# Start of a two-layer encoder kernel: the first transposes wait for the identity alone, and TensorE runs 20 products of zeros around them in place of 4

### What is the reference?

```python
for l in range(DEPTH):
    xn = rms_norm(x, norm_g[l])
    proj = xn @ w_in[l]
    (a_q, a_kv, a_kr, ...) = jnp.split(proj, split_at, axis=-1)
    ...
    x = x + jnp.sum(gates * branch, axis=2) @ w_out[l]
return rms_norm(x, final_norm_g)
```

### What was edited?

The semaphore of the two loads is split: the identity keeps `ident_in`, the norm's weights signal `gains_in`, which only VectorE's multiplication of row 0 waits for. The products of zeros go from 3 to 14 ahead of the first row's transposes, and from 1 to 6 behind them. An unused table (`fold`) and its signal are taken out, and one semaphore of the second stage serves both layers with a running count.

```diff
-                    idle_products(3)
-                    pe.wait_ge(ident_in, 32)
+                    idle_products(14)
+                    pe.wait_ge(ident_in, 16)
                     x_transposes(l, 0)
-                    idle_products(1)
+                    idle_products(6)
...
-                    pe.wait_ge(setup_done, FOLD)
...
             inc(act.dma_start(ident[:, :], c_ident), ident_in, 16)
-            inc(act.dma_start(gcol[:, 0:KC], norm_g[0:1].rearrange("a (k p) -> p (a k)", p=P)), ident_in, 16)
+            inc(act.dma_start(gcol[:, 0:KC], norm_g[0:1].rearrange("a (k p) -> p (a k)", p=P)), gains_in, 16)
...
-                dve.wait_ge(ident_in, 32)
+                dve.wait_ge(gains_in, 16)
                 dve.wait_ge(row0_half, HALF_TURNED)
...
-                if s == 6:
-                    dve.wait_ge(ident_in, 32)
-                    dve.tensor_tensor(fold[:, :], ident[:, 0:HD], ident[:, HD:2 * HD], ALU.add).then_inc(setup_done, 1)
...
-                                        inc(act.activation(ak_high[0:QA, :, toks], bank, ACT.Copy), ak_set[l])
+                                        inc(act.activation(ak_high[0:QA, :, toks], bank, ACT.Copy), ak_set)
...
-                                dve.wait_ge(ak_set[l], i + 1)
+                                dve.wait_ge(ak_set, l * ST + i + 1)
```

More of the change, by code:

```diff
@@ L225, in build @@
         ident = sb("ident", [P, P])
-        fold = sb("fold", [P, HD])
         gcol = sb("gcol", [P, KC + 3])
@@ L297, in build @@
         setup_done = sem("setup_done")
-        HALFPOW, IDLE, MASKED_ROWS, FOLD = 1, 2, 6, 7
+        HALFPOW, IDLE, MASKED_ROWS = 1, 2, 6
         ROW_KINDS = (2, 3, 0, 1)
@@ L338, in build @@
         aq_set = each_layer("aq_set")
-        ak_set = each_layer("ak_set")
+        ak_set = sem("ak_set")
+        gains_in = sem("gains_in")
         stack_high = each_layer("stack_high")
```

### Where does the old version spend its time?

How to read it: one execution, slowest core, us unless ns; L and a number is a source line. 1 busy time by engine, 2 the same in 40 slices (tenths; PEclk the granted TensorE clock), 3 DMA queues, 4 the chain that set the end, 5 groups by cost and what they waited for, 6 DMA issues and landing times.

```text
span 2661.4 us, 36328 instructions
## 1 busy us (share of the span) xinstructions
PE 2612.6 (98%) x13644; PEld 2197.4 (83%) x13644; DVE 1295.8 (49%) x2731; ACT 1081.5 (41%) x2206; POOL 1011.5 (38%) x730
## 2 busy tenths in 40 slices
PE   9999999999999999999999999999999999999998
PEld 7788887888888888888887888788888888888887
DVE  5683468622444365533346825595234443655323
ACT  4594118602444525511226921294024444354111
POOL 3373426433433242233324734363343352412332
PEclk9999999999999999999999999999999999999999
DMA  6001110021121231112420011100211114111122
GB/s 197 16 9 38 50 36 21 2 71 41 44 55 44 63 100 31 40 40 68 141 64 10 9 48 48 41 8 21 60 43 44 48 44 113 48 40 31 50 107 91
DMA packets 201416, 138.02 MB, mean 52 GB/s; under 512 B 20968, under 2 KB 187496, under 8 KB 201208
## 3 DMA queue, kind: packets, MB, share of 16 engines
q1 hardware_dynamic: 186236, 129.14, 17.1%
q10 hardware_dynamic: 15008, 6.56, 0.9%
HBM read 120.77 MB, written 19.10 MB: 53 GB/s over the span
## 4 chain that ended last, share of the span: by engine, by line
PE 87%; ACT 7%; DVE 4%; issue 1%; POOL 1%; DMA 1%; ACTq 0%; POOLq 0%; DVEq 0%; SPq 0%
PE ps L985 25%; PE ps L948 10%; PE ps L950 10%; PE ps L949 10%; PE ps L1189 4%; PE ps L1051 3%; PE ps L1053 3%; PE ps L1052 3%; PE ps L1250 2%; PE ps L1162 2%; PE ps L1163 2%; PE ps L1174 2%; PE ps L1212 2%; ACT prob L1604 2%; ACT pt_slots L1749 1%
## 5 line engine op out<-in xcount | busy, mean ns | idle before, releaser
L2487 POOL CAST wh<-wraw 128x1024 fp32r<-128x1024 f32 (+3 forms) x148 | 166.4, 1124 | 1324.7 <-PE ps L985 633.1
L948 PE MATMUL ps<-xh,wh 128*128 128x512 f32 x1072 | 420.2, 392 | 2.2 <-ACT pt_split L1835 2.2
L950 PE MATMUL ps<-xh,wl 128*128 128x512 f32 x1072 | 417.5, 389 | 0.0
L949 PE MATMUL ps<-xl,wh 128*128 128x512 f32 x1072 | 417.1, 389 | 0.0
L2489 POOL TENSOR_TENSOR wl<-wraw,wh 128x1024 fp32r<-128x1024 f32 (+3 forms) x148 | 389.8, 2634 | 11.9
L985 PE MATMUL ps<-xh,wh 128*128 128x512 f32 x912 | 373.1, 409 | 2.6 <-DVE yl L2088 1.1
L985 PE MATMUL ps<-xh,wl 128*128 128x512 f32 x912 | 363.4, 399 | 0.0
L985 PE MATMUL ps<-xl,wh 128*128 128x512 f32 x912 | 362.7, 398 | 0.0
L1659 ACT ACTIVATE gs<-ps 128x512 f32<-128x512 f32 x96 | 57.0, 598 | 521.0 <-PE ps L950 517.7
L948 PEld LDWEIGHTS ps<-xh,wh 128*128 128x128 f32 x1072 | 201.3, 188 | 43.8 <-ACT pt_split L1835 3.0
L950 PEld LDWEIGHTS ps<-xh,wl 128*128 128x128 f32 x1072 | 201.2, 188 | 42.2
(11 more groups left out here) (310 smaller groups left out, 5337.9 us busy)
## 6 DMA issues: line engine op xcount, KB each, us to landing
wraw<-in_w_in_dram SPq DMA_DIRECT2D x128, 512.0 KB, 3.9
acc<-in_x_dram SPq DMA_DIRECT2D x16, 512.0 KB, 7.5
wraw<-in_w_branch_dram SPq DMA_DIRECT2D x64, 128.0 KB, 4.0
wraw<-in_w_out_dram SPq DMA_DIRECT2D x16, 512.0 KB, 3.6
dil_out<-cst ACTq DMA_DIRECT2D x96, 66.0 KB, 1.6
toep<-toep_row SPq DMA_DIRECT2D x16, 256.0 KB
xres<-acc SPq DMA_DIRECT2D x8, 512.0 KB, 2.6
acc<-xres SPq DMA_DIRECT2D x8, 512.0 KB, 7.6
```

Source lines behind the costliest of these rows:

```text
L948: pe.matmul(dst, ah, bh, start=i == 0, stop=False)
L949: pe.matmul(dst, ah, bl, start=False, stop=False)
L950: last = pe.matmul(dst, al, bh, start=False, stop=i == len(ks) - 1)
L2487: inc(pool.tensor_copy(high, raw), w_hi[l])
```

### How fast was the old version?

| what | us |
|---|---|
| median of 3 runs | 2663.66 |
| profiled execution, its own time | 2663.23 |
| its span | 2661.4 |
| TensorE busy (98% of the span) | 2612.6 |
| identity: from issue to landing (median of the one issue) | 4.1 |
| gcol: from issue to landing | 8.3 |
| longest wait of TensorE between 22 and 400 us | 1.7 |

### What did the forecast say?

TensorE's own order was taken as the bound, busy 98% of the span from about 21 us. Row 1's transposes, at about 15.6 + 1.0 + 5.3 + 2.3 = 24.2 us less overlap, come 7.5 us later: 2671.0 us, range 2668.2 to 2672.8.

### Faster or slower?

Run time stayed within half a per cent, up by 0.27%.

| | before | after |
|---|---|---|
| median, us | 2663.7 (2661.21 to 2665.23, 9 runs) | 2671.08 (2668.99 to 2671.73, 9 runs) |
| span of the profiled execution, us | 2661.4 | 2669.3 |
| TensorE busy, us | 2612.6 | 2623.7 |

The ratio is 1.0027, 95% interval 1.0018 to 1.0037: 7.4 us slower. In the two spans the difference is 7.9 us.

The account below looks back on a forecast made before the run.

Parts of the forecast that it names:

- The price of a product: Zeros ahead of row 0's transposes: 1.71 us each at the low clock, 0.86 to 0.95 us at full; eleven more 9.5 to 10.4 us.
- What the warm clock gives back: Row 0 to row 1: transposes 1.00 us in place of 1.97, twelve products 2.3 us in place of 3.2.
- The conclusion, that six products outlast the split: Behind row 0's transposes: six zero products, 5.2 to 5.7 us, last longer than row 0's drain and split, 11.47 to 13.18 us before.
- The claim that the released semaphore gains nothing: Row 0's transposes: splitting the semaphore offers 1.6 us, but zeros ending near 15.4 to 16.4 us leave no gain.
- The claim that nothing later absorbs the delay: After the opening: no later slack of 7.5 us; TensorE's longest wait between 22 and 400 us is 1.7 us.
- The forecast of 7.5 us at row 1's transposes: Row 1's transposes begin at about 24.2 us, less some overlap, against 16.41 us: 7.5 us later.
- its sum: Start of row 1's transposes: about 15.6 + 1.0 + 5.3 + 2.3 = 24.2 us, with 15.6 for the end of the front zeros.
- its other three terms: Up to row 1's transposes: row 0's transposes 1.0 us, six zero products 5.3 us, twelve products 2.3 us.
- the overlap that it took off: Row 1's transposes: the 24.2 us was lessened by some overlap, of unstated size, giving 7.5 us later.
- The rival, a product of zeros at half the price with the clock at full: Opening zeros: at half cost warm they end near 10 us, time about 2662.5 us; no separate chance given.

### Why was the prediction right?

The forecast was 2671.0 us, in a range of 2668.2 to 2672.8; 2671.08 us was measured.

- *Main cause: TensorE runs its queue in order, and the 16 added products of zeros take longer than the waits they stand in.* The 14 products ahead of the first row's transposes occupy TensorE from 1.64 to 16.3 us, while the row they hold back is scaled at 7.86 us; the 6 behind occupy 5.15 us, while that row's parts are ready at 19.54 us and TensorE comes free at 22.34 us. Row 1's transposes start at 24.44 us in place of 16.30. With the zeros alone and the old shared semaphore the kernel took 2671.14 us; with the signals alone and the old 3 and 1 products 2663.48 us, against 2663.26 us of the old kernel beside them.

- *The price of a product was read rightly.* A product of zeros (128x512, f32) shows as two records. Eleven extra products at 0.86 to 0.95 us were to put the end of the zeros at 15.4 to 16.4 us; it came at 16.3 us. The six products behind the transposes took 5.15 us with the clock at full, so the true price is the lower one, 0.86 us. The end still came at the top of the range because the clock rose later in this execution than in the one before the change, on which the forecast rested. A weight load shows the clock: it takes 0.34 us at the low one and 0.19 us at the full one. The last long load started at 6.07 us and the first short one at 6.71 us, against 4.94 us in the execution before. The 1.8 us more at half the pace cost about 0.9 us, the distance from 15.4 to 16.3 us. The loads after, and below them those before:

```profile
5.22 0.34 PEld L1107 LDWEIGHTS ps<-rope_b 128*128 128x128 f32 x1 [0.52 <-issue]
6.07 0.34 PEld L1107 LDWEIGHTS ps<-rope_b 128*128 128x128 f32 x1 [0.52 <-issue]
6.71 0.19 PEld L1107 LDWEIGHTS ps<-rope_b 128*128 128x128 f32 x1 [0.30 <-issue]
7.14 0.19 PEld L1107 LDWEIGHTS ps<-rope_b 128*128 128x128 f32 x1 [0.24 <-issue]
```

```profile
4.37 0.33 PEld L1107 LDWEIGHTS ps<-rope_b 128*128 128x128 f32 x1 [0.52 <-issue]
4.94 0.19 PEld L1107 LDWEIGHTS ps<-rope_b 128*128 128x128 f32 x1 [0.24 <-issue]
```

- *What the warm clock gives back was sized rightly.* From 10 to 14 us the granted clock was 0.50 before and 1.00 after. The eight transposes of row 0 take 0.87 us in place of 1.97 (forecast 1.00), the six products behind them 5.15 us (forecast 5.2 to 5.7), and the twelve projection products ahead of row 1's transposes 24.60 - 22.34 = 2.3 us in place of 3.2. Together that is about 2 us of relief against 10 us of delay: the front group ends 6.8 us later than the wait for gcol did, and the back group takes 3.4 us more. The forecast took 11.47 to 13.18 us of the old kernel for the drain and split of row 0. That stretch of the chain is the one product of zeros at the low clock; VectorE's first low part ended at about 13.0 us. The conclusion, that six products outlast the split, held all the same.

- *The claim that the released semaphore gains nothing held, in the changed kernel and alone.* In the changed kernel the transposes wait for zeros and not for gcol. With the signals alone (2663.48 us, 3 and 1 products) they did start 1.5 us earlier, at 8.03 us, but row 1's transposes came only 0.13 us earlier: the gain turned into a new wait, in which VectorE's subtraction for row 0 (two SBUF operands) overlaps GpSimd's split of a weight tile. One of its two halves then took 2.46 us in place of 0.69. TensorE's waits there went with a fall of its clock to half from 13 to 19.6 us, so that row 1's own projection even started 1.05 us later than in the old kernel.

- *The claim that nothing later absorbs the delay held to half a microsecond.* The shift is 8.1 us at 29 us, 8.4 us at about 1257 us and 7.9 us near the end, with TensorE 98% busy. The forecast of 7.5 us at row 1's transposes was 0.6 us too small: the front group ended 0.7 us later than in its sum (16.3 us, not 15.6), its other three terms came out 0.3 us shorter together, and the overlap that it took off was already out of the chain's times.

- *That forecast and median lie 0.1 us apart is luck.* The nine runs of the changed kernel reach from 2668.99 to 2671.73 us, and two errors cancel: the shift at the start was 0.6 us larger than forecast, while the medians differ by 7.4 us where the two profiled spans differ by 7.9 us. Against the 28 later runs of the old kernel the loss is 7.8 us.

- *The rival, a product of zeros at half the price with the clock at full, is refuted* by the 28 records for 14 products and the 0.43 us from one short load to the next, two of them to a product.

- *What I did not foresee* concerns a gentler version, not this one. With 5 and 2 products, which end within the old kernel's waits (8.3 and 11.1 us), I expected 2662.5 us, 1.2 us under the old kernel; it took 2663.26 us. VectorE's subtraction ran into GpSimd's and TensorE began the projection at 12.94 us, only 0.1 us earlier than in the old kernel; it had stood idle for 1.86 us before that, and then ran at the low clock until about 16.5 us, so that row 1's transposes started 0.6 us later than in the old kernel. In this version, then, the fitted warm-up won nothing. That a later GpSimd split would free the 1.2 us was not tried.

### What carries over to other kernels?

Filler work on an engine that runs in order is free only while it is shorter than the wait it fills: take its price from the trace (here 0.86 us for each 128x512 product of f32 at the full clock, 1.71 us at the low one), find when the held-back operand is ready (7.9 and 19.5 us), and stop before that. Compare what the clock can give back in that stretch (2 us here) with what the filler takes before adding any. And when a wait is taken away and the time stays, look at the next engine in the chain for an operation that has become longer than its usual self.

### What did the runs show of the hardware that was not expected?

**VectorE stands still beside GpSimd.** The subtraction of 128x512 elements takes 0.68 to 0.69 us alone and 2.46 us when it starts 0.04 us after a GpSimd subtraction of 1.94 us: it ends 0.56 us after that one. The group of line L1918, VectorE's two subtractions, with 5 and 2 products of zeros (least, median and greatest length in ns, first and last start):

```profile
L1918 DVE TENSOR_TENSOR xl<-att,xh x2: 679/1570/2461, 10.4 to 12.8; 128x512 fp32r<-128x512 f32 x2
```

The Trainium skill, in "SBUF — State Buffer", section "SBUF: two separate sides", states that VectorE operations with two SBUF inputs and GpSimd operations that read SBUF share a pair of ports as an exclusive lock for a whole instruction, and the other one is blocked. By that rule the blocked operation takes the rest of the other one and its own time, and the trace agrees: about 1.9 + 0.6 us.

**The moment at which the clock rises differs between executions of the same opening.** The first short weight load came at 4.94 us in the kernel before, 6.71 us in the kernel after, 6.63 us with 14 and 6 products on the shared semaphore and 7.56 us with 14 and 1, with the first product at 1.64 or 1.65 us in each. The same three products of zeros took 4.31 us in the kernel before and 5.08 us with the signals alone. The Trainium skill, in "TensorE: Matmul & The Clock Gate", section "Part 1: The HAM clock gate (the "warmup" mystery)", calls the count of slow products at the start run-variable; these four loads agree. The column of the granted clock reads 1.00 in the first microseconds, where the loads of 0.34 us show the low clock, so in these traces it is not to be trusted ahead of the first change.

**A dip of the clock in the second layer can come or stay away.** Between 1430 and 1450 us TensorE waits briefly, and the clock fell there in five of the six profiled executions. Busy time by engine, granted clock, DMA share and GB/s in two stretches, first of the kernel after:

```profile
1430.00:1440.00 10.00, 9.54 (x52) 7.26 (x51) 5.76 (x17) 5.26 (x13) 2.20 (x4) 1.00 0.01 2
1440.00:1450.00 10.00, 7.90 (x32) 5.82 (x31) 6.67 (x10) 7.22 (x12) 5.35 (x7) 0.83 0.00 0
```

and of the kernel with 14 products ahead of row 0's transposes and 1 behind, the one without the fall:

```profile
1430.00:1440.00 10.00, 9.26 (x52) 7.12 (x50) 5.60 (x13) 6.15 (x12) 2.33 (x5) 1.00 0.01 2
1440.00:1450.00 10.00, 7.88 (x42) 6.27 (x43) 7.49 (x12) 9.22 (x17) 6.74 (x7) 1.00 0.00 0
```

With 14 and 1 products the delay against the kernel before is 6.7 us at about 1250 us and 5.0 us at about 2580 us, so in this execution 1.7 us was won back in between, where its clock stayed at 1.00. That fits the runs of the kernel after: seven lie between 2670.78 and 2671.73 us with a mean clock of 0.998, and two at 2669.0 us with 0.999. The runs with 14 and 1 products do not sort themselves so: six with 0.998 and three with 0.999 lie together between 2667.88 and 2668.85 us, and only the one at 2670.20 us has 0.997. What the dip costs in a run, and why it stays away, is therefore not settled. It means that differences under 2 us in this kernel say little about the opening, and that of the 2.7 us between 14 and 6 products and 14 and 1, row 1's start explains 1.8 us; that the dip is the rest is not shown for the medians.
